# A hybrid attention layer on eight cores: the second output unit as three products with its low part by GpSimd, a further place for a query unit, and a new order of the query and block work

**Profile.** One profiled execution on the slowest core, in us unless ns is written; L12 is line 12 of the kernel. 1 busy time (PEld: TensorE's weight loads), 2 busy tenths in 40 slices (PEclk: granted clock), 3 DMA queues, 4 the chain that ended last, 5 costly groups with the idle time before them and its releaser, 6 DMA issues.

```text
span 299.9 us, 4165 instructions; the slowest of 8 cores (296.5 to 299.9 us)
## 1 busy us (share of the span) xinstructions
PE 284.0 (95%) x1469; PEld 235.6 (79%) x1469; DVE 253.5 (85%) x386; ACT 216.2 (72%) x331; POOL 46.0 (15%) x55
## 2 busy tenths in 40 slices
PE   5999999998799999999999999989999999999990
PEld 1688999988798887688887876757888888888880
DVE  2676699978986889999996999888899879779595
ACT  3764774479678598989799997517998879878630
POOL 1002008004011410892354000000000000000000
PEclk9799999999999999999999999999999999999998
DMA  6999760499774068404746999999999999999101
GB/s 147 329 323 271 252 197 0 153 314 302 228 267 140 0 251 310 143 0 142 264 155 210 272 318 349 335 337 331 352 332 324 299 345 333 339 335 374 76 2 70
DMA packets 15237, 71.37 MB, mean 238 GB/s; under 512 B 1456, under 2 KB 1728, under 8 KB 8816
## 3 DMA queue, kind: packets, MB, share of 16 engines
q1 hardware_dynamic: 14912, 70.36, 71.4%
q0 software_dynamic: 304, 0.74, 0.9%
HBM read 70.57 MB, written 0.52 MB: 237 GB/s over the span
## 4 chain that ended last, share of the span: by engine, by line
PE 82%; DVE 11%; ACT 2%; DMA 2%; issue 2%; POOL 1%; DVEq 0%; SPq 0%; ACTq 0%
PE ps L1308 57%; PE ps L1356 8%; PE ps L1512 3%; PE ps L1499 3%; PE ps L1484 2%; PE ps L1639 2%; DVE w_lo L986 2%; DMA x_raw<-x_t 2%; DVE pt_lo L1135 2%; DVE p_wc L1119 2%; PE ps L1696 1%; PE ps L1718 1%; DVE k_slc L994 1%; PE ps L1475 1%; ACT k_slc L749 1%
## 5 line engine op out<-in xcount | busy, mean ns | idle before, releaser
L986 DVE TENSOR_TENSOR w_lo<-w_raw,w_hi 128x1024 fp32r<-128x1024 f32 (+3 forms) x126 | 138.3, 1149 | 10.4 <-ACT w_hi L742 10.0
L742 ACT ACTIVATE w_hi<-w_raw 128x1024 fp32r<-128x1024 f32 (+3 forms) x126 | 117.3, 984 | 16.5 <-DMA w_raw<-w_q 5.3
L1308 PE MATMUL ps<-w_hi,turned_hi 128*128 128x512 f32 (+1 forms) x68 | 26.5, 390 | 0.0
L1308 PE MATMUL ps<-w_hi,u_hi 128*128 128x512 f32 (+1 forms) x68 | 25.8, 379 | 0.0
L1308 PE MATMUL ps<-w_hi,turned_lo 128*128 128x512 f32 (+1 forms) x68 | 25.7, 378 | 0.0
L1308 PE MATMUL ps<-w_lo,turned_hi 128*128 128x512 f32 (+1 forms) x68 | 25.7, 377 | 0.0
L1308 PE MATMUL ps<-w_hi,u_lo 128*128 128x512 f32 (+1 forms) x68 | 25.6, 377 | 0.0
L1308 PE MATMUL ps<-w_lo,u_hi 128*128 128x512 f32 (+1 forms) x68 | 25.6, 377 | 0.0
L1135 DVE TENSOR_TENSOR pt_lo<-ps,pt_hi 128x512 fp32r<-128x512 f32 (+1 forms) x32 | 21.2, 684 | 2.8 <-ACT pt_hi L850 2.6
L850 ACT ACTIVATE pt_hi<-ps 128x512 fp32r<-128x512 f32 (+1 forms) x32 | 18.1, 595 | 1.9 <-PE ps L1499 1.7
L1308 PE MATMUL ps<-w_hi,xh 128*128 128x256 f32 (+3 forms) x56 | 18.6, 333 | 0.0
(11 more groups left out here) (205 smaller groups left out, 649.7 us busy)
## 6 DMA issues: line engine op xcount, KB each, us to landing
w_raw<-w_up SPq DMA_DIRECT2D x16, 1024.0 KB, 20.8
w_raw<-w_down SPq DMA_DIRECT2D x16, 1024.0 KB, 22.7
w_raw<-w_gate SPq DMA_DIRECT2D x8, 1024.0 KB, 7.1
w_raw<-w_q SPq DMA_DIRECT2D x4, 1024.0 KB, 6.6
w_raw<-w_cmp_w SPq DMA_DIRECT2D x4, 1024.0 KB, 8.8
w_raw<-w_branch SPq DMA_DIRECT2D x4, 1024.0 KB, 5.6
w_raw<-w_out SPq DMA_DIRECT2D x4, 1024.0 KB, 14.4
x_raw<-x_t SPq DMA_DIRECT2D x5, 512.0 KB, 10.9
```

What stands on the lines that cost most here:

```text
L742: act.activation(hi_of(n)[:, tiles], unit(w_raw, RAW_SLOT, n)[:, tiles], ACT.Copy).then_inc(w_hi_ready, 1)
L986: dve.tensor_tensor(lo_of(n)[:, tiles], unit(w_raw, RAW_SLOT, n)[:, tiles], hi_of(n)[:, tiles], ALU.subtract).then_inc(w_lo_ready, 1)
L1308: done = pe.matmul(to, stat, moving[columns], start=first and n == 0, stop=last and n == 2)
```

**Starting point.**

- median of 3 runs: 300.86 us (299.58 to 301.44)
- the profiled execution, its own time: 301.69 us
- its span on the slowest core (core 2): 299.9 us; all cores 296.5 to 299.9 us
- granted TensorE clock, mean of each core: 0.989 to 0.996
- busy: TensorE / VectorE / ScalarE / GpSimd: 284.0 / 253.5 / 216.2 / 46.0 us
- chain that ended last, by engine: TensorE 82%, VectorE 11%, ScalarE 2%, DMA 2%, issue 2%

**Task.**

```python
h = x                                    # (1, 1024, 1024) float32
mix = hybrid_mixer(h, w_in, ...)         # two attention mixers side by side
h = layer_norm(alpha * h + mix, ln1_g, ln1_b)
ff = jnp.square(jax.nn.relu(h @ w_up)) @ w_down        # 1024 -> 4096 -> 1024
h = layer_norm(alpha * h + ff, ln2_g, ln2_b)

def hybrid_mixer(u, w_in, ...):
    q_a, kc, vc, ks, vs, kw, vw, g_a, q_b, k_b, v_b, gate_a, gate_b = split(u @ w_in)
    # nsa: compressed blocks (hidden 256, gelu), selected blocks (16 of 16: all), window 512
    k_cmp, v_cmp = compress_blocks(kc, w1k, w2k), compress_blocks(vc, w1v, w2v)
    o_a = nsa_attention(q_a, k_cmp, v_cmp, ks, vs, kw, vw, sigmoid(g_a))
    o_b = banded_attention(q_b, k_b, v_b, window=128, sinks)
    y_a, y_b = o_a @ w_branch_a, o_b @ w_branch_b
    merged = sigmoid(gate_a) * y_a + sigmoid(gate_b) * y_b
    return merged @ w_out
```

**Change tried.**

`out1` is now split as the other units are: ScalarE writes its high part, GpSimd (after its last softmax scaling) its low part, and TensorE takes it in three products. The merged activations of that unit get a high and a low part of their own, so the copy of the first half of them by ScalarE comes in two pieces. The ring of raw places has one more place, used once, by `q0`. The turns of the second mixer's queries move from hidden piece 2 to piece 7, and their high and low parts behind the split of `cmp_w1_2`. The split of `q0` and the block work come in another order, and GpSimd's copies of the own tokens wait for less. The diff, cut to its core:

```diff
+TOKENS_AT = 155
-RAW_RING = ([(3 + 8 * i, 0, LAST) for i in range(5)] + [(67, INPUT_READ + 6, LAST), (WINDOW_KEYS_AT, U["out0"], LAST)]
+RAW_RING = ([(3 + 8 * i, 0, LAST) for i in range(5)] + [(TOKENS_AT, U["q0"], U["q0"])] + [(67, INPUT_READ + 6, LAST), (WINDOW_KEYS_AT, U["out0"], LAST)]
-WHOLE = [U["out0"], U["out1"]]
+WHOLE = [U["out0"]]
+POOL_UNIT = U["out1"]
 def low_parts(n, half):
-    return 2 * SPLIT.index(n) + half + 1
+    return 2 * [m for m in SPLIT if m != POOL_UNIT].index(n) + half + 1
-             "project_kw": -0.2, "project_ks": -0.2}
+             "project_kw": -0.2, "project_ks": -0.2, ("o_low", 0): -3.0, ("o_low", 1): -3.0}
 # sync engine, load_unit
+            elif RAW_RING[RAW_SLOT[n]][0] == TOKENS_AT:
+                sp.wait_ge(xl_ready, len(X_PARTS))
 # GpSimd
         pool.wait_ge(xl_ready, len(X_PARTS))
-        pool.wait_ge(unit_done, U["q2"] + 1)
-        pool.wait_ge(q_turned, 2)
+        pool.wait_ge(unit_done, U["q1"] + 1)
         pool.tensor_copy(xoh[:, :, :], xh[:, :, OWN:SEQ]).then_inc(own_copied, 1)
...
         for _, n in ORDER["pool"]:
             scale(*PARTS[n])
+        for half in range(2):
+            pool.wait_ge(w_hi_ready, high_parts(POOL_UNIT, half))
+            tiles = halves_of(POOL_UNIT)[half]
+            pool.tensor_tensor(lo_of(POOL_UNIT)[:, tiles], unit(w_raw, RAW_SLOT, POOL_UNIT)[:, tiles],
+                               hi_of(POOL_UNIT)[:, tiles], ALU.subtract).then_inc(pool_lo_ready, 1)
 # ScalarE
-        for name in ("kb", "v0", "v1", "q0"):
+        for name in ("kb", "v0", "v1"):
             split(U[name])
         act.wait_ge(unit_done, U["kb"] + 1)
         keys_high("swa", KB_BANK)
+        values_high(0)
+        split(U["q0"])
+        blocks_high(0)
         split(U["q1"])
-        values_high(0)
-        blocks_high(0)
         values_high(1)
         split(U["q2"])
...
-        blocks_high(1)
         for group in range(GATED_GROUP + 1, len(VALUES)):
             values_high(group)
...
         split(U["q3"])
+        act.wait_ge(unit_done, U["q0"] + 1)
+        blocks_high(1)
         query_rows(0)
         split(U["cmp_w1_0"])
         queries_high("swa")
-        split_half(U["cmp_w1_1"], 0)
+        split(U["cmp_w1_1"])
         query_rows(1)
-        split_half(U["cmp_w1_1"], 1)
-        queries_high("nsa")
...
                 split_half(*BESIDE[n])
+                if n == 1:
+                    queries_high("nsa")
...
-        for name in ("out2", "out3"):
+        for name in ("out1", "out2", "out3"):
             split(U[name])
-        for half, to in enumerate((turned, turned_hi)):
+        for half in range(2):
             act.wait_ge(merged_turned, half + 1)
-            act.activation(to[:, half * HT:(half + 1) * HT, :],
-                           ps[:, MT_BANK + half, :].rearrange("p (t q) -> p t q", t=HT), ACT.Copy).then_inc(mt_ready, 1)
+            rows = ps[:, MT_BANK + half, :].rearrange("p (t q) -> p t q", t=HT)
+            if half == 0:
+                act.activation(turned[:, 0:QT, :], rows[:, 0:QT, :], ACT.Copy).then_inc(mt_ready, 1)
+                act.activation(turned_hi[:, QT:HT, :], rows[:, QT:HT, :], ACT.Copy).then_inc(mt_ready, 1)
+            else:
+                act.activation(turned_hi[:, HT:KT, :], rows, ACT.Copy).then_inc(mt_ready, 1)
             split(U[f"up{half}"])
 # VectorE
-        for name in ("kb", "v0", "v1", "q0"):
+        for name in ("kb", "v0", "v1"):
             split(U[name])
         blocks(0)
-        keys_low("swa", KB_BANK, (0, 1))
-        split(U["q1"])
         values_low(0)
+        split(U["q0"])
         blocks(1, (0, 1))
         values_low(1)
-        split(U["q2"])
+        split(U["q1"])
         blocks(1, (2, 3))
         values_low(GATED_GROUP)
+        split(U["q2"])
         blocks_low(0)
-        keys_low("swa", KB_BANK, (2, 3))
+        keys_low("swa", KB_BANK)
         for group in range(GATED_GROUP + 1, len(VALUES)):
-            if group == len(VALUES) - 1:
-                blocks_low(1)
             values_low(group)
+        split(U["q3"])
+        blocks_low(1)
...
-        split(U["q3"])
         split(U["cmp_w1_0"])
         queries_low("swa")
         split(U["cmp_w1_1"])
-        queries_low("nsa")
...
                 split_half(*BESIDE[n])
+                if n == 1:
+                    queries_low("nsa")
...
+        def merged_low(tiles, count):
+            half = tiles.start // HT
+            dve.wait_ge(mt_ready, count)
+            rows = ps[:, MT_BANK + half, :].rearrange("p (t q) -> p t q", t=HT)
+            dve.tensor_tensor(turned_lo[:, tiles, :], rows[:, tiles.start - half * HT:tiles.stop - half * HT, :],
+                              turned_hi[:, tiles, :], ALU.subtract).then_inc(mt_lo_ready, 1)
         merge(0)
         split(U["out2"])
         merge(1)
+        merged_low(slice(QT, HT), 2)
         split(U["out3"])
-        dve.wait_ge(mt_ready, 2)
-        dve.tensor_tensor(turned_lo[:, HT:KT, :], ..., turned_hi[:, HT:KT, :], ALU.subtract).then_inc(mt_lo_ready, 1)
+        merged_low(slice(HT, KT), 3)
 # TensorE
-                pe.wait_ge(w_lo_ready, low_parts(n, half))
+                if n == POOL_UNIT:
+                    pe.wait_ge(pool_lo_ready, half + 1)
+                else:
+                    pe.wait_ge(w_lo_ready, low_parts(n, half))
...
-            elif piece == 2:
+            elif piece == 7:
                 pe.wait_ge(vt_copied, 1)
                 turn_queries("nsa")
...
             weights_ready(n, t)
+            if k == QT:
+                pe.wait_ge(mt_lo_ready, 1)
...
-        for _ in range(2):
-            pe.matmul(ps[:, UP_BANK[1], :], turned[:, 0, :], turned[:, 0:HT, :].rearrange("p t q -> p (t q)"),
+        for _ in range(4):
+            pe.matmul(ps[:, UP_BANK[1], 0:QUARTER], turned[:, 0, :], turned[:, 0:QT, :].rearrange("p t q -> p (t q)"),
                       start=True, stop=True)
```

More of the change, by code:

```diff
@@ L129, in ring, with high_parts @@
     return slots, before, uses
+def high_parts(n, half):
+    return 2 * SPLIT.index(n) + half + 1
+POOL_UNIT = U["out1"]
 def low_parts(n, half):
-    return 2 * SPLIT.index(n) + half + 1
+    return 2 * [m for m in SPLIT if m != POOL_UNIT].index(n) + half + 1
 RAW_SLOT, RAW_BEFORE, RAW_USE = ring(RAW_RING, range(len(UNITS)))
@@ L275, in attention_order @@
                     start = max([free[engine]] + [ends[k][count - 1] + handover(k, engine) for k, count in need.items() if count > 0])
-                    ready.append((start - eager.get(kind, 0.0), rank, engine, kind, n, start))
+                    ready.append((start - eager.get((kind, n), eager.get(kind, 0.0)), rank, engine, kind, n, start))
         _, _, engine, kind, n, start = min(ready)
@@ L421, in layer @@
     w_lo_ready = sem("w_lo_ready")
+    pool_lo_ready = sem("pool_lo_ready")
     unit_done = sem("unit_done")
@@ L983, in split_half @@
         def split_half(n, half):
-            dve.wait_ge(w_hi_ready, low_parts(n, half))
+            dve.wait_ge(w_hi_ready, high_parts(n, half))
             tiles = halves_of(n)[half]
@@ L1203, in _ @@
         merge(1)
+        merged_low(slice(QT, HT), 2)
         split(U["out3"])
-        dve.wait_ge(mt_ready, 2)
-        dve.tensor_tensor(turned_lo[:, HT:KT, :], ps[:, MT_BANK + 1, :].rearrange("p (t q) -> p t q", t=HT),
-                          turned_hi[:, HT:KT, :], ALU.subtract).then_inc(mt_lo_ready, 1)
+        merged_low(slice(HT, KT), 3)
         for name in ("up0", "up1"):
@@ L1654, in _ @@
                 turn_merged(1)
-        pe.wait_ge(mt_lo_ready, 1)
+        pe.wait_ge(mt_lo_ready, 2)
         for i in range(len(SUM_PARTS)):
```

**Forecast.** TensorE, busy 284.0 of the 299.9 us span, was taken to bound the kernel. A hidden-layer gain of 2.2 us less 0.45 us at the output product made 1.75 us: 299.1 us, range 296.8 to 301.4 us.

**Outcome.** The edit cost 3.3% of the run time.

The changed kernel takes 310.6 us (median of three runs, 310.36 to 311.18; with a fourth of 344.68 us the median is 310.89) beside 300.8 us (four runs): 1.0334 times the time of before, 95% interval 1.029 to 1.0379. It is some 10 us slower, where 1.75 us faster was forecast.

The account below looks back on a forecast made before the run.

Parts of the forecast that it names:

- the new order of the block and query work: Ahead of the hidden layer, where TensorE has no waits: reordering this work should change nothing.
- some 0.5 us of the gain may come back there: In the attention, where VectorE is nearly full: part of the 2.7 us is lost again, so 2.2 us is counted.
- both waits should go: 2.7 us: Hidden layer: TensorE's waits of 1.1 us for query rows and 1.6 us for a low part both vanish.
- The term of 2.2 us: Hidden layer: gain counted from removing both TensorE waits, 2.7 us, after some comes back in the attention.
- ScalarE's late copy, 1.15 us past its need: Output product: a third unit's split, 1.95 us, ahead of ScalarE's copy of turned activations makes it about 1.15 us late.
- 0.7 us by three products instead of whole matmuls: Output product: one whole unit of 3.60 us takes 2.9 us as three products, so TensorE saves 0.7 us.
- GpSimd's low part should not be waited for: Output product: GpSimd's low part has several microseconds to spare, so no wait for it is expected.
- forecast at a cost of 0.45 us: Output product: net cost of this place, with the three products' gain and ScalarE's late copy, 0.45 us.
- The strongest rival of the prediction: Attention takes back the hidden-layer gain, ScalarE's late copy remains, GpSimd slows VectorE: 301.5 us; no chance of its own.

**Why the prediction was wrong.**

**The main cause of the measured 10 us.** The change gave two small items of VectorE's work, the low parts of mixer B's attention output, an eagerness of -3.0 us in the ordering program. In its plan VectorE always had other work ready, so they went to the end of its list, in the trace from 116.0 and 120.7 us to 178.0 and 178.3 us. TensorE's branch products need them and stood still for 7.5 us, and then ran at half clock for some 4.5 us, which cost 2.4 us more. Shown from both sides: these two entries (the hold) alone, added to the kernel before, gave 310.8 us beside 300.7 us, and the changed kernel without them took 303.9 instead of 310.6 us. This is the step that failed: the prediction's sum has no term for these two entries, though they stand in the diff. It said that the new order of the block and query work should change nothing, and of the attention only that some 0.5 us of the gain may come back there.

**The step "both waits should go: 2.7 us".** It said that moving the turns of the second mixer's queries from piece 2 to piece 7 of the hidden layer frees TensorE of a wait of 1.1 us for these queries' rows and of one of 1.6 us for a weight's low part. The first went. The second moved: with the query part alone (the output unit's part and the two entries left out) the wait for a weight's low part was 1.75 us instead of 1.59 us, one weight unit later, and the kernel took 300.11 us beside 300.7 us (ratio 0.9978, 0.9946 to 1.0009). The mistake was in the length of a piece: twelve matmuls in 1.45 us were taken as one piece. A piece has six (two tiles in three products), 0.72 us; the description of the kernel ahead of the prediction has the same error. From the turns at 72.3 us the five pieces up to the next unit give TensorE 3.6 us of work, while the queries' parts and the weight's low part behind them need until 77.95 us. The term of 2.2 us was 0.6 us, and the interval of the measurement reaches to nothing.

**The step "ScalarE's late copy, 1.15 us past its need".** ScalarE has to split a third unit ahead of its copy of the turned activations. Right in size: with the hold and GpSimd's subtraction left out TensorE waited 1.02 us for that copy, and from the first transpose of the merged rows to the first output product 3.1 us passed instead of 1.9. With GpSimd's subtraction there, a delay of VectorE's merge took most of this place: 0.28 us for the copy and 1.0 us for the merge.

**The step "0.7 us by three products instead of whole matmuls".** Right: from the first output product to the layer norm's first transpose 14.9 us passed on the median core of the changed kernel, 15.5 us before. Where the wait ahead of the branch products was taken out and GpSimd's subtraction kept, the same stretch took 15.6 us: with VectorE late, the gain was gone.

**The step "GpSimd's low part should not be waited for".** True, TensorE never waited for it, and beside the point. While GpSimd subtracted for 5.2 us, a merge of VectorE took 1.43 instead of 0.69 us and two low parts 4.55 instead of 2.35 us, 2.9 us in sum, and VectorE's later work, up to the layer norm, came late. The output unit's part of the change as a whole (`out1` as three products, with its low part by GpSimd) was forecast at a cost of 0.45 us. From the last weighing of values to the layer norm's first transpose the median core took 26.4 us before and with the query part alone, 27.0 us with the output unit but without GpSimd's subtraction, and 27.6 us with it. So every core paid 1.2 us: 0.6 us near what was forecast, and 0.6 us that GpSimd's slowing of VectorE adds. On 2 of the 8 cores of the profiled execution the pauses of the layer norm also brought the low clock, 6.0 us for a stretch of 4.5 us; on another chip, where the kernel before took 300.9 us, the kernel without the hold took 301.1 to 302.0 us with 0.94 us of filling matmuls more at that place, and 300.4 and 301.7 us with GpSimd's subtraction left out. By the slowest core the output unit cost 3.8 us (303.9 us with it, 300.1 us without it, both without the hold), but this has another part: the slowest core in the profiled execution had waited 3.2 us for its input at the start of the kernel and then run at half clock for 6 us, which has nothing to do with the output unit. How the rest divides between such cores and the clock at the layer norm was not separated. The strongest rival of the prediction had GpSimd slow VectorE while the late copy remains, at 301.5 us; it left out the clock, and the hold as well.

The parts don't add up by themselves: the hold cost 10.1 us alone and 6.7 us where the output unit was there too. In the changed kernel ScalarE got ahead in the long wait, so its copy was in time, and the layer norm's pauses were shorter (1.3 instead of 1.9 us), with none of its eight cores at a low clock there. How much of the difference this makes was not measured.

**What to carry to other kernels.**

A priority in an ordering program isn't a time: on an engine that is nearly always busy, a handicap of 3 us can put an item off to the end of its list, here by some 60 us. After any change to such weights, read where the item lands in the list, and who waits for it. Work given to GpSimd beside a full VectorE has to be priced with what it does to VectorE's own instructions, not with GpSimd's time alone. When a wait is to be removed by moving its cause, count the work between the new place and the next need in instructions, not in named pieces, or the wait just moves on.

**What the hardware showed.**

- GpSimd beside VectorE: a VectorE instruction with both inputs in SBUF took 1.43 us instead of 0.69 us (`merged<-merged,side_b`), while one with an input from PSUM took its 0.69 us in the midst of GpSimd's subtraction (`merged<-sig,ps`, at 178.40). The Trainium skill, page SBUF — State Buffer, section "Who interferes with whom", says that a VectorE instruction with two SBUF inputs contends with a GpSimd instruction that reads SBUF, and that one with at most one SBUF input, outside the two-port performance modes, doesn't. The traces agree with both halves, by the numbers above. The merge got longer by 0.74 us, where GpSimd's two instructions took 2.4 and 2.8 us; the traces don't show what VectorE did meanwhile.
- The clock: 7.5 us without matmuls took TensorE from 1.00 to 0.50, and it stayed there for about 4.5 us of full work. A wait of 3.2 us on one core near the start brought 0.50 as well, for 6 us. The layer norm's two pauses, of 1.3 and 0.6 us, took two of eight cores to a low clock and left the others alone, with the same program; with pauses of 0.7 and 0.6 us, in the profiled execution of the kernel before, none of the eight fell.
- A wait of 7.5 us that the profile puts down to "issue" was a wait for another engine: VectorE's instruction that ended 0.1 us before TensorE resumed, in the timeline, named it, and the experiments bore it out.
